# Running one chunk's sparse attention and finish beside the next chunk's projections in a two-group attention layer

## The chip, the cores and the metric

The kernel runs on one Trainium2 chip, on eight cores. Each core computes one batch element, and the cores exchange nothing. A core has five engines that each work through a list of their own in order and wait for one another by semaphores: PE (matrix multiplies into eight PSUM banks), ACT (exponentials, logarithms and copies), DVE (elementwise work and sums), POOL (small masks, and here also the issue of the weight loads) and SP (issue of the other DMA transfers). The metric is device time in microseconds (us) of the slowest core; lower is better.

## The reference

One layer with two groups of eight heads that share one input projection. Group A selects for each query the 256 best keys by an indexer and attends to these by softmax; group B is stick-breaking attention. Both are gated, joined and projected back.

```python
def reference(x, norm_gain, w_in, q_norm_gain, k_norm_gain, rel_bias, w_out):
    h = rms_norm(x, norm_gain[layer])
    proj = jnp.einsum('bld,dp->blp', h, w_in[layer])          # L = 2048, D = 1024, P = 5200
    q_a, k_a, v_a, g_a, q_i, k_i, w_i, q_b, k_b, v_b, g_b = split_columns(proj)
    # q_a, k_a: rms_norm per head of 64
    o_a = dsa_sparse_attention(q_a, k_a, v_a, q_i, k_i, w_i, rel_bias) * jax.nn.silu(g_a)
    o_b = stick_breaking_attention(q_b, k_b, v_b) * jax.nn.silu(g_b)
    x = x + jnp.einsum('blm,md->bld', jnp.concatenate([o_a, o_b], axis=-1), w_out[layer])

# sparse attention: score[t,s] = sum_i w[t,i] * relu(q_idx[t,i] . k_idx[s])   (16 index heads of 64)
#   keep the 256 largest s <= t; softmax(q.k / 8 + bias(t - s)) over them, times v
# stick-breaking: z = q.k / 8;  A[t,s] = sigmoid(z) * prod_{s<j<t} (1 - sigmoid(z[t,j])), s < t; times v
```

## The kernel before

A core works through its 2048 tokens in four chunks of 512, one after the other, each in four query tiles of 128. The keys and values of all chunks so far stay in SBUF. Each operation is written down in a Python list per engine as it is called, and the engine runs its list in that order; a wait is added where an operation reads or overwrites what another engine or a DMA has still to finish. So the order of the calls is the order on every engine.

A chunk c has these stages:

- **Norm** (`emit_norm`, line 418): four x tiles are loaded by SP into two buffers `xt`, normalized, transposed on PE and written as `hTc` (features by tokens).
- **First projections** (`emit_proj1`, line 452): index keys `kTi`, index weights `ws`, and eight groups for the index queries `qTi`. A group is eight matmuls of 128x512 over the 1024 features.
- **Second projections** (`gen_proj2`, line 469): eight weight slabs, four groups each, for `kTa`, `Va`, `kTb`, `Vb`, `qTa`, `qTb` and the two halves of the gate `sg`; 32 steps.
- **Indexer and bisection** (`gen_index_bisect`, line 519), for the query tiles in two pairs. An index step takes one index head: for each stretch of up to 512 keys and each tile of the pair a matmul into bank 1 or 2, a relu on ACT into one of three buffers (`R32`, line 541), and a multiply-add on DVE into `score` (line 552). That is 2(c+1) such tiles a step, 16 steps a pair. Then 22 steps of bisection: for each of the two tiles one pass of DVE over the scores counts those above a threshold (line 589), and small operations move the threshold. At the end a mask row is made (line 621), transposed on PE and copied into `maskT`.
- **Stick-breaking attention** (`gen_attnB`, line 653): one step per head and key tile, 8(4c+4) + 3 in all. A step has a score matmul (line 677), two ACT operations, a second score matmul and a triangular one (lines 689, 691), an exponential (704), the value matmuls (714) and four updates of `accB` on DVE (727). The diagonal tiles pass through POOL as well.
- **Sparse attention** (`gen_attnA`, line 743): one step per head and key tile, 8(4c+4) + 2 in all: score matmul (761), exponential (783), product with `maskT` (789), value matmuls (800).
- **Finish** (`emit_finish`, line 825): the gated outputs `mixed` are transposed into `hTc`, multiplied by the two slabs of `w_out`, added to x (loaded again by SP, line 842) and stored.

The order of a chunk is norm, first projections, then two streams mixed step by step, then sparse attention, then finish. The two streams are the indexer with bisection on one side, and second projections followed by stick-breaking on the other. `run_interleaved` (line 860) always takes the next step of the stream that has done the smaller share of its given total; the totals fix the mix.

Weights come by slabs of 1024 x 512 as bf16 (1 MB in SBUF). `load_slab` (line 339) is issued by POOL and uses the two slab buffers in turn, over all stages, so that the load of one slab can run under the groups of the one ahead; it may not start before the last matmul that reads the buffer's old content.

Of the kernel before, what the change touches and what calls it, by code (L numbers as in the profile page):

```python
# [214 lines left out]
def build(L=2048, niter=22, dbg=False):  # L215
    NT = L // 128
    NCH = L // 512
# [61 lines left out]
    junk = sb("junk", [128, 1024], BF16)  # L279
    NP32 = 6  # L280
# [137 lines left out]
    def emit_norm(c):  # L418
        for j in range(4):
# [20 lines left out]
            for c8 in range(8):  # L440
# [11 lines left out]
    def emit_proj1(c):  # L452
# [3 lines left out]
        evac_copy(kTi[:, tok0:tok0 + 512], bk[:], [bkey], [("kTi", c)])  # L456
        for j in range(4):
# [4 lines left out]
        S.alias([("qTi", f8) for f8 in range(8)], ["mixed"])  # L462
        for half in range(2):
            sl, sk = load_slab([(0, 2048 + 512 * half, 512)])
            for f in range(4):
                bk, bkey = fm_matmuls(sl, sk, f)
                evac_copy(qTi[:, 4 * half + f, :], bk[:], [bkey], [("qTi", 4 * half + f)])

    def gen_proj2(c):
# [8 lines left out]
        sl, sk = load_slab([(0, 512, 512)])  # L478
# [4 lines left out]
        sl, sk = load_slab([(0, 1024, 512)])  # L483
# [5 lines left out]
        sl, sk = load_slab([(0, 3664, 512)])  # L489
# [4 lines left out]
        sl, sk = load_slab([(0, 4176, 512)])  # L494
# [448 lines left out]
```

How the kernel before makes its waits and increments, by code:

```python
    def emit(self, engine_obj, eng, sems):  # L134
        waited = {}
        for op in self.ops[eng]:
            for d in op.deps:
                s, v = d.tok_sem, d.tok_val
                if waited.get(s, 0) >= v:
                    continue
                engine_obj.wait_ge(sems[s], v)
                waited[s] = v
            ins = op.fn(engine_obj)
            if op.is_dma:
                ins.then_inc(sems[op.tok_sem], 16)
            elif op.needed:
                ins.then_inc(sems[op.tok_sem], 1)
        if eng == "sp":
            for op in self.final_wait_ops:
                s, v = op.tok_sem, op.tok_val
                if waited.get(s, 0) >= v:
                    continue
                engine_obj.wait_ge(sems[s], v)
                waited[s] = v
```

## Time and profile before

| | us |
|---|---|
| median of 3 runs (2607.59 to 2614.98) | 2614.13 |
| profiled execution, time | 2603.61 |
| profiled execution, span of its slowest core | 2602.1 |
| sparse attention of chunk 2 (span from its start) | 93.7 |
| finish, norm and first projections up to chunk 3's first index step | 81.3 |
| second projections of chunk 3, with index steps | 175 |
| the rest of stick-breaking of chunk 3, with indexer and bisection | 562 |

The profile shows one execution on the slowest of the eight cores. Its page gives the busy time of each engine, the chain of work that ended last and the costliest groups of instructions. Other views give the busy time by stretch, the instructions in order of time, or all instructions of one line with their durations. "PEclk" is the granted TensorE clock as a share of its higher level (2.4 GHz); 0.50 is its lower level (1.2 GHz). An entry such as `x8` says how many instructions a row stands for; the brackets at a row's end give the idle time of the engine ahead of it and what ended it. A busy time of PE is modelled at its end, so a busy PE need not be at its peak.

### The profile page before, as it was taken

Reading aid. Unit: us, or ns where it says so; the run is one execution under the profiler, and the core shown is the slowest. Engines: PE = TensorE matmul, PEld = TensorE weight load, DVE = VectorE, ACT = ScalarE, POOL = GpSimd, SP = SyncE. Lnnn points to the kernel's source line nnn. Section 1 sums busy time; section 2 is a strip of 40 time slices with the busy share of each in tenths; the row PEclk is TensorE's granted clock in tenths of the full one; section 3 lists DMA queues with packets and bytes.
Section 4 is the critical chain, followed back from the end, with each engine's and each line's share of the span. In section 5 each row is a group of like instructions: output and inputs, shape, how many; then the busy total and the mean of one; then the engine's idle time right before and its main releaser. Section 6 shows DMA issues by size and latency. Waiting matters only on the chain.

```text
span 2602.1 us, 32147 instructions; the slowest of 8 cores (2581.1 to 2602.1 us)
## 1 busy us (share of the span) xinstructions
PE 1598.3 (61%) x7143; PEld 582.6 (22%) x7143; DVE 1564.3 (60%) x3997; ACT 1230.4 (47%) x2706; POOL 168.2 (6%) x337
## 2 busy tenths in 40 slices
PE   1855547666556557666664577577755666554796
PEld 0322222221112222122111123222211211111332
DVE  1472523495697325587568966245699566799553
ACT  1434513346446234355663466144544666444672
POOL 0002100000110000000000000000000000000000
PEclk9985568865555677665555555787755555555556
DMA  5540254410002253300000020542200000000201
GB/s 105 81 65 1 33 118 65 65 17 1 1 1 33 66 101 49 49 1 1 1 1 1 1 33 1 128 69 35 33 1 1 1 1 1 1 1 1 33 1 57
DMA packets 73121, 81.56 MB, mean 31 GB/s; under 512 B 15423, under 2 KB 66664, under 8 KB 72808
## 3 DMA queue, kind: packets, MB, share of 16 engines
q0 software_dynamic: 62400, 51.52, 13.6%
q1 hardware_dynamic: 10536, 28.00, 3.5%
q8 instruction: 65, 1.06, 0.2%
q14 instruction: 120, 0.98, 0.1%
HBM read 122.61 MB, written 9.97 MB: 51 GB/s over the span
## 4 chain that ended last, share of the span: by engine, by line
PE 31%; DVE 24%; issue 19%; ACT 17%; DMA 6%; POOL 1%; DVEq 1%; ACTq 1%; SPq 0%; POOLq 0%
PE B L363 8%; DVE accB L727 7%; DVE maskrow L589 6%; PE B L537 5%; ACT p L544 4%; PE B L372 4%; DMA xt<-x 3%; PE B L761 3%; PE B L691 3%; ACT p L680 3%; ACT p L681 3%; DVE score L552 3%; DMA slab<-w_in 2%; PE B L800 2%; ACT p L704 2%
## 5 line engine op out<-in xcount | busy, mean ns | idle before, releaser
L552 DVE SCALAR_TENSOR_TENSOR score<-p,ws,score 128x512 f32<-128x512 f32 (+3 forms) x570 | 356.0, 680 | 197.8 <-ACT p L544 194.5
L589 DVE TENSOR_SCALAR_CACHE_REDUCE maskrow<-score,bis 128x384 bf16<-128x384 f32 (+13 forms) x308 | 442.5, 1474 | 0.1
L537 PE MATMUL B<-kTi,qTi 64*128 64x512 bf16 (+2 forms) x608 | 258.1, 466 | 175.0 <-ACT p L544 167.7
L727 DVE SCALAR_TENSOR_TENSOR accB<-accB,gsb,B 128x64 f32<-128x64 f32 x960 | 268.5, 280 | 160.8 <-PE B L714 54.3
L544 ACT ACTIVATE p<-B 128x512 f32<-128x512 f32 (+2 forms) x608 | 308.1, 540 | 103.2 <-PE B L537 77.4
L689 PE MATMUL B<-qTb,kTb 64*128 64x512 bf16 (+1 forms) x320 | 167.1, 522 | 259.0 <-ACT p L704 252.8
L691 PE MATMUL B<-p,negtri_s 128*128 128x512 bf16 (+1 forms) x320 | 167.5, 523 | 229.6 <-POOL p L684 122.3
L702 ACT ACTIVATE gsb<-B 128x4 f32<-128x4 f32 (+3 forms) x288 | 49.7, 173 | 532.9 <-DVE accB L727 369.4
L363 PE MATMUL B<-hTc,slab 128*128 128x512 bf16 x800 | 240.8, 464 | 40.6 <-DMA slab<-w_in 34.8
L681 ACT ACTIVATE p<-p 128x512 bf16<-128x512 f32 (+1 forms) x320 | 180.9, 565 | 36.7 <-ACT p L680 0.8
L704 ACT ACTIVATE p<-B 128x512 bf16<-128x512 f32 (+1 forms) x320 | 169.6, 530 | 27.1 <-PE B L691 26.4
L761 PE MATMUL B<-qTa,kTa 64*128 64x512 bf16 (+1 forms) x320 | 170.2, 534 | 17.8 <-ACT p L783 17.8
L680 ACT ACTIVATE p<-B 128x512 f32<-128x512 f32 (+1 forms) x320 | 171.8, 537 | 2.9
L677 PE MATMUL B<-qTb,kTb 64*128 64x512 bf16 (+1 forms) x320 | 172.1, 538 | 0.0
L783 ACT ACTIVATE p<-B,b_s 128x512 bf16<-128x512 f32 (+3 forms) x256 | 154.1, 603 | 32.9 <-PE B L761 18.2
L789 DVE TENSOR_TENSOR p<-p,maskT 128x512 bf16<-128x512 bf16 (+1 forms) x320 | 121.0, 382 | 76.4 <-PE B L761 38.6
L372 PE MATMUL B<-slab,hTc 128*128 128x512 bf16 (+1 forms) x640 | 144.0, 379 | 17.5 <-DVE maskrow L589 10.1
L800 PE MATMUL B<-Va,p 128*128 128x65 bf16 x1088 | 114.3, 238 | 39.5 <-DVE p L789 36.1
L537 PEld LDWEIGHTS B<-kTi,qTi 64*128 64x128 bf16 x608 | 51.4, 99 | 369.6 <-issue 365.1
L363 PEld LDWEIGHTS B<-hTc,slab 128*128 128x128 bf16 x800 | 86.7, 113 | 170.7 <-issue 116.4
L714 PE MATMUL B<-Vb,p 128*128 128x64 bf16 x1088 | 115.5, 238 | 3.8 <-POOL p L706 2.8
L691 PEld LDWEIGHTS B<-p,negtri_s 128*128 128x128 bf16 x320 | 33.2, 104 | 370.7 <-issue 370.6
(83 smaller groups left out, 1573.5 us busy)
## 6 DMA issues: line engine op xcount, KB each, us to landing
slab<-w_in POOLq DMA_DIRECT2D x40, 1024.0 KB, 8.4
xt<-x SPq DMA_DIRECT2D x32, 512.0 KB, 4.5
slab<-w_out POOLq DMA_DIRECT2D x8, 1024.0 KB, 11.5
out<-xt SPq DMA_DIRECT2D x16, 512.0 KB, 2.9
scr<-scr SPq DMA_DIRECT2D x1, 1536.0 KB, 15.4
slab<-w_in POOLq DMA_DIRECT2D x8, 128.0 KB, 5.4
btab<-scr SPq DMA_DIRECT2D x2, 512.0 KB, 12.5
slab<-w_in POOLq DMA_DIRECT2D x4, 32.0 KB, 4.6
```

The source lines that it names most:

```text
L363: S.pe(lambda e, c8=c8, bk=bk, sl=sl, c0=c0: e.matmul(out=bk[0:ncols_feat, :], lhsT=sl[:, c8, c0:c0 + ncols_feat], rhs=hTc[:, c8, :], star ...
L372: S.pe(lambda e, c8=c8, bk=bk, sl=sl: e.matmul(out=bk[:, 0:ncols], lhsT=hTc[:, c8, j * 128:(j + 1) * 128], rhs=sl[:, c8, col0:col0 + ncols ...
L537: S.pe(lambda e, bk=bk, f8=f8, base=base, scn=scn, w=w, j=j: e.matmul(out=bk[:, 0:w], lhsT=qTi[base:base + 64, f8, j * 128:(j + 1) * 128], ...
L544: S.act(lambda e, bk=bk, r=r, w=w: e.activation(out=r[:, 0:w], in_=bk[:, 0:w], func=AF.Relu), reads=[bkey], writes=[rk])
L552: S.dve(lambda e, dst=dst, r=r, w=w, j=j, hh=hh: e.scalar_tensor_tensor(out=dst, in0=r[:, 0:w], scalar=ws[:, j, hh:hh + 1], in1=dst, op0=A ...
L589: S.dve(lambda e, sc_t=score[b], Si=Si, b=b, mr=maskrow[b]: e.tensor_scalar(out=mr[:, 0:Si], in0=sc_t[:, 0:Si], scalar1=bis[:, b, 3:4], sc ...
L680: S.act(lambda e: e.activation(out=e1[:, 0:w], in_=zb[:, 0:w], func=AF.Exp), reads=[zkey], writes=[e1k])
L681: S.act(lambda e: e.activation(out=SP[:, 0:w], in_=e1[:, 0:w], func=AF.Ln, bias=1.0, scale=1.0), reads=[e1k], writes=[SPk])
L691: S.pe(lambda e: e.matmul(out=lb[:, 0:w], lhsT=negtri[:], rhs=SP[:, 0:w], start=False, stop=True), reads=[SPk, "negtri"], writes=[lkey])
L704: S.act(lambda e: e.activation(out=Ap[:, 0:w], in_=lb[:, 0:w], func=AF.Exp), reads=[lkey], writes=[Apk])
L727: S.dve(lambda e, jj=jj: e.scalar_tensor_tensor(out=accB[:, jj, h, :], in0=accB[:, jj, h, :], scalar=gsb[:, gb, jj:jj + 1], in1=pbk[:, jj ...
L761: S.pe(lambda e: e.matmul(out=sbk[:, 0:w], lhsT=kTa[base:base + 64, f, a * 128:(a + 1) * 128], rhs=qTa[base:base + 64, f, i0 * 128:512], s ...
```

## The change

The chunk loop now makes one region per chunk. After the norm, which stands alone, two streams are mixed: first projections followed by indexer and bisection of chunk c on one side; sparse attention and finish of chunk c-1, then second projections and stick-breaking of chunk c on the other. The last chunk's sparse attention and finish follow behind the loop. The indexer of chunk c may not be written before the last step of sparse attention of chunk c-1 has been; until then its stream takes empty steps, which count as done in the mix. The finish waits in the same way for the first projections.

The stages that now stand beside each other get buffers of their own, and others give up space for it. `mixed` no longer shares memory with `qTi`; the finish transposes into a new `mixedT` through bank 3 and uses banks 4 and 5. The bias table `btab` becomes bf16 (loaded in four pieces through f32 buffers). The relu buffers go from three to two, the two mask rows become one, and the counts of the bisection write their by-product as 8-bit into a relu buffer. Slabs no longer alternate: the first projections use slab 0, the second projections slab 1, and the finish takes one of `w_out` into each.

```diff
-    maskrow = [sb("maskrow0", [128, L], BF16), sb("maskrow1", [128, L], BF16)]
+    maskrow1 = sb("maskrow0", [128, L], BF16)
+    maskrow = [maskrow1, maskrow1]
...
-    def load_slab(pieces, src=None):
+    def load_slab(pieces, src=None, slot=0):
...
-        i = slab_ctr[0] % 2
-        slab_ctr[0] += 1
+        i = slot
...
-    R32 = p32[0:3]
-    E32 = p32[3:5]
+    R32 = p32[0:2]
+    E32 = p32[2:4]
...
     def gen_proj2(c):
...
-        sl, sk = load_slab([(0, 512, 512)])
+        sl, sk = load_slab([(0, 512, 512)], slot=1)
...
-                    ri = rctr[0] % 3
+                    ri = rctr[0] % 2
...
-                    S.dve(lambda e, sc_t=score[b], Si=Si, b=b, mr=maskrow[b]: e.tensor_scalar(
-                        out=mr[:, 0:Si], in0=sc_t[:, 0:Si], scalar1=bis[:, b, 3:4], scalar2=None,
+                    S.dve(lambda e, sc_t=score[b], Si=Si, b=b, jk=R32[b][:].bitcast(mybir.dt.uint8): e.tensor_scalar(
+                        out=jk[:, 0:Si], in0=sc_t[:, 0:Si], scalar1=bis[:, b, 3:4], scalar2=None,
...
             for j in (2 * jp, 2 * jp + 1):
                 i = 4 * c + j
+                if c >= 1:
+                    while ("A", c - 1) not in flags:
+                        yield
...
+        if c + 1 < NCH:
+            while ("proj1", c + 1) not in flags:
+                yield
+        wo = [load_slab([(0, 0, 512)], src=w_out, slot=0), load_slab([(0, 512, 512)], src=w_out, slot=1)]
...
+        for _ in gen_norm(c):
+            pass
+
+        def stream_d(c=c):
+            yield from gen_proj1(c)
+            yield from gen_index_bisect(c)
+
+        def stream_e(c=c):
+            if c >= 1:
+                yield from gen_attnA(c - 1)
+                yield from gen_finish(c - 1)
             yield from gen_proj2(c)
             yield from gen_attnB(c)
 
-        run_interleaved([gen_index_bisect(c), chain()], [n_ib, n_b + 32])
...
+        n_d = 13 + n_ib
+        n_e = 32 + 8 * na + 3 + ((n_steps_A(c - 1) + 9) if c >= 1 else 0)
+        run_interleaved([stream_d(), stream_e()], [n_d, n_e])
```

What this does to the order shows at three places. The first is PE in chunk 2, where the second projections go from the values `Va` (tokens by features, line 372, or 377 after the change) to the keys `kTb` (line 363, or 368). Lines 537 and 547 are the index matmuls. Before:

```order
L372 MATMUL B7<-slab0,hTc 128x512 x8
L537 MATMUL B1<-kTi,qTi 128x512
L537 MATMUL B2<-kTi,qTi 128x512
L537 MATMUL B1<-kTi,qTi 128x512
L537 MATMUL B2<-kTi,qTi 128x512
L537 MATMUL B1<-kTi,qTi 128x128
L537 MATMUL B2<-kTi,qTi 128x256
L363 MATMUL B6<-hTc,slab1 128x512 x8
```

After, in the same chunk, the slab change from `kTb` to the values `Vb` and the step behind it:

```order
L368 MATMUL B7<-hTc,slab1 128x512 x8
L377 MATMUL B6<-slab1,hTc 128x512 x8
L547 MATMUL B1<-kTi,qTi 128x512
L547 MATMUL B2<-kTi,qTi 128x512
L547 MATMUL B1<-kTi,qTi 128x512
L547 MATMUL B2<-kTi,qTi 128x512
L547 MATMUL B1<-kTi,qTi 128x128
L547 MATMUL B2<-kTi,qTi 128x256
L377 MATMUL B7<-slab1,hTc 128x512 x8
```

Before, the group behind a slab change reads the other slab; now it reads the same one, and in chunk 2 it stands right behind the last group that reads the old content.

The second is PE from the end of sparse attention (lines 761 and 800; 777 and 816 after). Before, the end of chunk 2's, then finish (833, 848), norm (437), first projections (363, 372) and the first index step (537):

```order
L761 MATMUL B<-qTa,kTa 128x128
L800 MATMUL B<-Va,p_7 128x65 x3
L800 MATMUL B<-Va,p_6 128x65 x2
L800 MATMUL B<-Va,p_7 128x65
L833 MATMUL B<-ident_s,qTi 128x128 x32
L848 MATMUL B<-slab,hTc 128x512 x64
L437 MATMUL B<-ident_s,xs 128x128 x32
L363 MATMUL B<-hTc,slab 128x512 x8
L372 MATMUL B<-slab,hTc 128x16 x32
L363 MATMUL B<-hTc,slab 128x512 x64
L537 MATMUL B<-kTi,qTi 128x512 x6
```

After, the steps of chunk 2's sparse attention among which chunk 3's first projections stand:

```order
L377 MATMUL B2<-slab0,hTc 128x16 x8
L777 MATMUL B5<-qTa,kTa 128x128
L816 MATMUL B6<-Va,p16_7 128x65 x3
L777 MATMUL B4<-qTa,kTa 128x512
L816 MATMUL B6<-Va,p16_6 128x65 x2
L777 MATMUL B5<-qTa,kTa 128x512
L816 MATMUL B6<-Va,p16_7 128x65
L368 MATMUL B1<-hTc,slab0 128x512 x8
```

The finish and the index steps have moved behind the sparse attention's last step, the norm ahead of its first, and the projections' groups between its steps, here with three steps of attention between the last `ws` group and the first `qTi` group.

The third is DVE at the end of chunk 3's second bisection. Before, counts (589) and the updates of `accB` (727) in turn, up to the mask rows (621):

```order
L595 TENSOR_SCALAR bis<-bis 128x1 x2
L603 SCALAR_TENSOR_TENSOR bis<-bis 128x1 x2
L727 SCALAR_TENSOR_TENSOR accB<-accB,gsb,B 128x64 x8
L589 TENSOR_SCALAR maskrow,bis<-score,bis 128x1920
L589 TENSOR_SCALAR maskrow,bis<-score,bis 128x2048
L595 TENSOR_SCALAR bis<-bis 128x1 x2
L608 TENSOR_TENSOR bis<-bis 128x1 x2
L727 SCALAR_TENSOR_TENSOR accB<-accB,gsb,B 128x64 x8
L621 TENSOR_SCALAR maskrow<-score,bis 128x1920
```

After:

```order
L605 TENSOR_SCALAR bis<-bis 128x1 x2
L613 SCALAR_TENSOR_TENSOR bis<-bis 128x1 x2
L599 TENSOR_SCALAR p_0,bis<-score,bis 128x1920
L599 TENSOR_SCALAR p_1,bis<-score,bis 128x2048
L605 TENSOR_SCALAR bis<-bis 128x1 x2
L618 TENSOR_TENSOR bis<-bis 128x1 x2
L634 TENSOR_SCALAR maskrow<-score,bis 128x1920
```

The updates of `accB` are gone from between the last 20 counts' pairs of this chunk (8 and 15 in chunks 1 and 2): they stand further ahead.

## Rows read from the trace of the kernel before

**Rows 1.** The page: span, busy time, one group of instructions, two DMA issues.

```profile
span 2602.1 us, 32147 instructions; the slowest of 8 cores (2581.1 to 2602.1 us)
...
PE 1598.3 (61%) x7143; PEld 582.6 (22%) x7143; DVE 1564.3 (60%) x3997; ACT 1230.4 (47%) x2706; POOL 168.2 (6%) x337
...
L727 DVE SCALAR_TENSOR_TENSOR accB<-accB,gsb,B 128x64 f32<-128x64 f32 x960 | 268.5, 280 | 160.8 <-PE B L714 54.3
...
xt<-x SPq DMA_DIRECT2D x32, 512.0 KB, 4.5
...
btab<-scr SPq DMA_DIRECT2D x2, 512.0 KB, 12.5
```

**Rows 2.** Busy time by stretch (start:end length), from chunk 2's sparse attention on.

```profile
core 2: us, PE busy (x) PEld busy (x) DVE busy (x) ACT busy (x) POOL busy (x), PEclk, DMA share, GB/s
1526.00:1619.70 93.70, 79.56 (x435) 30.53 (x432) 57.70 (x201) 70.19 (x145) 0.09 (x1) 0.50 0.14 24
1619.70:1701.00 81.30, 44.08 (x232) 21.35 (x232) 18.91 (x43) 14.88 (x38) 5.25 (x6) 0.74 0.56 120
1701.00:1876.00 175.00, 132.69 (x394) 42.05 (x392) 90.69 (x151) 87.64 (x168) 6.42 (x8) 0.77 0.28 43
1876.00:2438.00 562.00, 316.01 (x1468) 108.71 (x1468) 436.93 (x963) 289.29 (x641) 29.26 (x69) 0.50 0.00 1
2253.00:2411.00 158.00, 75.99 (x391) 28.22 (x391) 143.79 (x313) 65.24 (x153) 6.81 (x16) 0.50 0.00 1
```

**Rows 3.** Sums over three such stretches: finishes 0-2, norms 1-3, sparse attention 0-2.

```profile
sum 117.30, PE 69.31 PEld 30.77 DVE 28.39 ACT 6.14 POOL 3.31; mean PE 23.10 PEld 10.26 DVE 9.46 ACT 2.05 POOL 1.10
...
sum 81.80, PE 21.86 PEld 13.58 DVE 19.75 ACT 31.34 POOL 7.92; mean PE 7.29 PEld 4.53 DVE 6.58 ACT 10.45 POOL 2.64
...
sum 199.40, PE 152.40 PEld 59.22 DVE 131.41 ACT 142.54 POOL 2.09; mean PE 50.80 PEld 19.74 DVE 43.80 ACT 47.51 POOL 0.70
```

**Rows 4.** The slab loads' line: count, who waited for it, time to landing.

```profile
L346 POOL DMA_DIRECT2D slab<-w_in x52: 873/873/1246, 1.6 to 1842.8; - x52
...
  PE B L363: 34.8, 6
...
DMA to landing us min/median/max: 3.4/8.3/24.6
```

**Rows 5.** In order of time, chunk 1: start, length, engine, line, operation.

```profile
500.63 3.62 PE L363 MATMUL B<-hTc,slab 128*128 128x512 bf16 x8
...
504.83 0.89 POOL L346 DMA_DIRECT2D slab<-w_in  x1 [0.52 <-PE B L363]
...
513.27 9.76 PE L363 MATMUL B<-hTc,slab 128*128 128x512 bf16 x32 [7.60 <-DMA slab<-w_in]
```

**Rows 6.** In order of time, PE, first projections of chunk 1.

```profile
395.36 7.07 PE L363 MATMUL B<-hTc,slab 128*128 128x512 bf16 x32
```

**Rows 7.** In order of time, DVE, one index step of chunk 3.

```profile
2138.23 5.57 DVE L552 SCALAR_TENSOR_TENSOR score<-p,ws,score 128x512 f32<-128x512 f32 x8 [3.53 <-ACT p L544]
```

**Rows 8.** In order of time, PE, first matmuls of two stick-breaking steps.

```profile
2420.88 0.61 PE L677 MATMUL B<-qTb,kTb 64*128 64x512 bf16 x1
...
2423.76 0.61 PE L677 MATMUL B<-qTb,kTb 64*128 64x512 bf16 x1
```

**Rows 9.** The counts of chunk 3's second bisection: shortest/median/longest ns, first and last start.

```profile
L589 DVE TENSOR_SCALAR_CACHE_REDUCE maskrow<-score,bis x44: 2201/2274/2344, 2253.7 to 2413.5; 128x1920 bf16<-128x1920 f32 x22, 128x2048 bf16<-128x2048 f32 x22
```

**Rows 10.** In order of time, ACT, first and last operation of norm 0.

```profile
43.25 1.06 ACT L424 ACTIVATE junk<-xt 128x1024 bf16<-128x1024 f32 x1 [32.21 <-DMA xt<-x]
...
60.62 2.17 ACT L448 ACTIVATE hTc<-B,gain_s 128x128 bf16<-128x128 bf16 x8 [4.38 <-PE B L437]
```

**Rows 11.** In order of time, DVE, a threshold without a count, chunk 3.

```profile
2432.30 1.28 DVE L621 TENSOR_SCALAR maskrow<-score,bis 128x2048 bf16<-128x2048 f32 x1
```

More of the change, by code:

```diff
@@ L332, in build @@
     for r in range(2):
-        src = bass.AP(tensor=scr2_t, offset=128 * (r + 1), ap=[[8 * 384 - 1, 128], [384, 8], [1, 128]])
-        S.dma(lambda e, r=r, src=src: e.dma_start(out=btab[:, :, r, :], in_=src),
-              reads=["scr2"], writes=[("btab", r)], sem="c_btab%d" % r)
+        for hq in range(2):
+            stg = p32[2 + hq]
+            src = bass.AP(tensor=scr2_t, offset=128 * (r + 1) + hq * 4 * 384,
+                          ap=[[8 * 384 - 1, 128], [384, 4], [1, 128]])
+            S.dma(lambda e, stg=stg, src=src: e.dma_start(out=stg[:, :].rearrange("p (h t) -> p h t", h=4), in_=src),
+                  reads=["scr2"], writes=[("p32", 2 + hq)], sem="c_btab%d%d" % (r, hq))
+            S.dve(lambda e, stg=stg, r=r, hq=hq: e.tensor_copy(
+                out=btab[:, 4 * hq:4 * hq + 4, r, :], in_=stg[:, :].rearrange("p (h t) -> p h t", h=4)),
+                reads=[("p32", 2 + hq)], writes=[("btab", r)])
     slab_ctr = [0]
-    def load_slab(pieces, src=None):
+    def load_slab(pieces, src=None, slot=0):
         if src is None:
             src = w_in
-        i = slab_ctr[0] % 2
-        slab_ctr[0] += 1
+        i = slot
         key = ("slab", i)
@@ L409, in build @@
     out_ops = []
-    R32 = p32[0:3]
-    E32 = p32[3:5]
+    flags = set()
+    R32 = p32[0:2]
+    E32 = p32[2:4]
     SPt = p16[0:2]
@@ L461, in emit_proj1 @@
                   reads=[bkey], writes=[("ws", j)])
-        S.alias([("qTi", f8) for f8 in range(8)], ["mixed"])
+            yield
         for half in range(2):
@@ L642, in gen_index_bisect @@
                 i = 4 * c + j
+                if c >= 1:
+                    while ("A", c - 1) not in flags:
+                        yield
                 if 128 * (i + 1) <= TOPK:
@@ L845, in emit_finish @@
                 sl, sk = wo[half]
-                bk, bkey = proj_bank()
+                bi = 4 + half
+                bk, bkey = banks[bi], "B%d" % bi
                 for c8 in range(8):
                     S.pe(lambda e, c8=c8, bk=bk, sl=sl, jj=jj: e.matmul(
-                        out=bk[:], lhsT=hTc[:, c8, jj * 128:(jj + 1) * 128], rhs=sl[:, c8, :],
+                        out=bk[:], lhsT=mixedT[:, c8, jj * 128:(jj + 1) * 128], rhs=sl[:, c8, :],
                         start=(c8 == 0), stop=(c8 == 7)),
-                        reads=[sk, ("hTc", c8)], writes=[bkey])
+                        reads=[sk, ("mixedT", c8)], writes=[bkey])
                 S.dve(lambda e, bk=bk, sl_=sl_, half=half: e.tensor_tensor(
@@ L858, in emit_finish @@
             out_ops.append(o)
+            yield
     def run_interleaved(gens, totals):
@@ L884, in mark, with n_steps_A @@
         marks.append((name, {e: len(S.ops[e]) for e in S.ENGS}))
+    def n_steps_A(c):
+        return 8 * (4 * c + 4) + 2
     for c in range(NCH):
-        mark("norm%d" % c)
-        emit_norm(c)
-        mark("proj1_%d" % c)
-        emit_proj1(c)
-        mark("X%d" % c)
+        mark("R%d" % c)
         na = 4 * c + 4
-        n_b = 8 * na + 3
         n_ib = 2 * (16 + 2 + niter) + sum(((4 * c + j) // 8 + 1) for j in range(4))
-        def chain(c=c):
+        for _ in gen_norm(c):
[4 more added lines that the diff above has]
+        def stream_e(c=c):
+            if c >= 1:
+                yield from gen_attnA(c - 1)
+                yield from gen_finish(c - 1)
             yield from gen_proj2(c)
             yield from gen_attnB(c)
-        run_interleaved([gen_index_bisect(c), chain()], [n_ib, n_b + 32])
-        S.alias(["mixed"], [("qTi", f8) for f8 in range(8)])
-        mark("A%d" % c)
-        for _ in gen_attnA(c):
-            pass
-        mark("fin%d" % c)
-        emit_finish(c)
+        n_d = 13 + n_ib
+        n_e = 32 + 8 * na + 3 + ((n_steps_A(c - 1) + 9) if c >= 1 else 0)
+        run_interleaved([stream_d(), stream_e()], [n_d, n_e])
+    mark("tailA")
+    for _ in gen_attnA(NCH - 1):
+        pass
+    mark("tailF")
+    for _ in gen_finish(NCH - 1):
+        pass
     mark("end")
```

60 lines of the change are left out of this document (33 added, 27 removed).

## The prediction

> **What bounds the kernel now.** I read the page first [rows 1]: PE 61% and DVE 60% busy, no engine near full, so the time is set by waits between engines, stage by stage. Then the stretches by stage [rows 2]. For chunk 3 the order of time is: sparse attention of chunk 2 (93.7 us), then finish 2, norm 3 and the first projections (81.3 together), second projections beside the first indexer half (175), stick-breaking beside the rest of indexer and bisection (562). In the two long stretches DVE is busy 52% and 78%, PE 76% and 56%. The second projections run at clock 0.77, the attention stretches at 0.50, the lower of the two levels (1.2 GHz). The finish moves little: 69 us of PE work in 117.3 us over three chunks [rows 3]; the rest is waiting for transposes and x loads.
>
> Three paces are needed below. An index step of chunk 3 is eight tiles, 5.57 us on DVE, 0.70 each [rows 7]; so 2.8 us in chunk 1, 4.2 in chunk 2, 1.4 in chunk 0. A stick-breaking step that only waits for itself takes 2423.76 - 2420.88 = 2.9 us [rows 8], of which DVE's four updates are 4 x 0.28 = 1.12 us [rows 1]. In bisection 2 of chunk 3, 44 counts start from 2253.7 to 2413.5, 7.4 us per pair [rows 9], with 1.85 stick-breaking steps per pair by the order; DVE is busy in 143.8 us of the 158 from 2253 to 2411 [rows 2]. There DVE is all but the bound and a stick-breaking step costs 1.12 us instead of 2.9.
>
> **The change part by part.** Terms are on the profiled execution's 2603.6 us.
>
> *a. One slab for the second projections.* The largest term, and no part of the title. Before, slabs alternate, so a load runs under the four matmul groups of the slab ahead. After, all eight loads of a chunk go to slab 1; each waits for the last matmul of the slab before, and PE, in order, stands at the next group until it has landed. A load takes 8.3 us in the median [rows 4]. Where one was exposed before, PE ended a group at 500.63 + 3.62 = 504.25 and began the next slab at 513.27 [rows 5]: 9.0 us per gap. Only what stands on PE between the two groups can fill it, and the order shows that: an index step in 3 of 8 gaps in chunk 1, in none of 8 in chunk 2, in 4 of 8 in chunk 3. So 72 - 3 x 2.8 = 63.6, 72, and 72 - 4 x 5.57 = 49.7 us. Chunk 0 has seven loads on slab 1 and two on slab 0 that now wait: three gaps with one group of 1.8 us [rows 6] between (7.2 each), two with two index steps (6.2), one with one (7.6), two empty (9.0), one behind another load (2): 61.6. Together 247; less the 34.8 us that PE waits for slabs already [rows 4], less 12 for relu'd tiles that DVE works off in the gaps: **+200** (ends 90 and 240). The Trainium skill's page "DMA: Bandwidth & Descriptors" (Anatomy of one DMA) fits 2.0 us plus bytes/436e3 to such a load, an estimated 4.4 us for 1 MB; with it the term would be near half. The median of 8.3 us decides against it here.
>
> *b. First projections under sparse attention.* They use slab 0 alone, so the two loads of each chunk wait likewise, with two or three attention steps between, of 93.7 us / 98 steps [rows 2], about 1 us: 6 to 7 us each, six loads: **+41** (20 to 45).
>
> *c. Clock in the second projections.* After the exposed gap a slab's 32 matmuls took 9.76 us [rows 5], where 32 in one piece took 7.07 [rows 6]. Nine slabs in chunk 0 at +2.7 give 24. In chunks 1 to 3 a group costs about 1.8 / 0.77 = 2.3 us; at the lower level 3.6 [rows 5], so at most 96 x 1.3 = 125 more. **+40** (0 to 149), nearer to the low end, because index matmuls and groups still alternate as they do now. The Trainium skill's page "TensorE: Matmul & The Clock Gate" (HAM oscillation) tells of a kernel whose matmuls wait for a DMA in each tile and so start every tile at the lower clock; that rule speaks against this change. By it the sum would be at the upper end, which is a rival below; the 9.76 us agree in part.
>
> *d. What sparse attention covers.* The guard at the head of the indexer holds its stream until all of the sparse attention has been written out; the steps it spins away are counted as done. So the attention runs beside the first projections' 13 steps alone. PE is idle in 47 of its 199.4 us [rows 3]; if these took up all of the projections' work, 48 us would go; if nothing fits and their 27 groups run at 3.6 instead of 1.8 us, 49 are added. **0** (-48 to +49): the attention steps are in order on PE at the low clock, and each waits for its own exponentials.
>
> *e. Norm.* Its first x loads now stand ahead of the finish's in SP's queue and land early. Norm 0 with its loads there took 43.25 to 62.8 [rows 10], 19.6 us; three norms take 81.8 [rows 3]: **-23** (-26 to -10).
>
> *f. Finish beside index steps.* Its PE work costs what it did. Each of the nine later rows waits for an x load, 4.5 us [rows 1], because SP issues it behind the output of the row ahead. DVE stands at the addition meanwhile, with index accumulations queued behind it. An index step stands ahead of it in five of nine, 5 x 4.5: **-22** (0 to -117, all of [rows 3]).
>
> *g. Balance of the two streams.* Spun steps make the index stream run late: 8, 15 and 20 bisection steps of chunks 1 to 3 come after stick-breaking has ended. Bisection alone is no slower for DVE, but 4, 9 and 13 stick-breaking steps move from beside it to the second indexer half, where each costs 2.9 instead of 1.12 us: 26 x 1.78 = **+46** (0 to 80).
>
> *h. Fewer buffers.* Two relu buffers instead of three, over 608 index tiles: 0 to 0.1 us each, **+18** (0 to 60), since a tile's relu and sum just fit twice 0.70. One mask row: the second of a pair waits for the first's transposes, six pairs, 0 to 2.9 us: **+8** (0 to 17). The bias table by four staged loads on SP ahead of the x loads: 0 to 12.5 us [rows 1], **+5**. Counts now write 8-bit; no row shows that. A threshold without a sum runs 1.28 us for 2048 columns [rows 11] against 2.34 for a count [rows 9], both writing bf16, so the sum sets the pace, not the output type: 0 (ends: as fast as the threshold, 308 counts less some 200 us; or as slow as a score update, 0.70 / 512, plus 80).
>
> The last sparse attention and finish stay bare as they are. **Sum**: 200 + 41 + 40 + 0 - 23 - 22 + 46 + 18 + 8 + 5 = +313, 2917 us on the profiled execution; it lies 10.5 us under the median 2614.1, which gives 2927; I say **2920**.
>
> **The rivals.** *Gaps half filled*: DVE's sums and the bisections take half of each gap, the clock holds. Then a is 94, b 20, c 0: 2760. For it: in chunks 0 and 1 bisection steps stand beside some gaps. Against it: DVE's evacuations wait for the same PE groups in order. *Clock down throughout*: c 149 and d +49, 3085. For it the 0.50 of the attention stretches; against it 0.77 with waits already inside. *Faster*: the loads land before PE wants them. With a at -35, b and c 0, and all else as taken, the sum is -3, a tie: that is the point from which it decides, and each microsecond of gap over 39 loads adds 39 us. If besides the finish hides whole (-117) and the projections fit the idle PE (-48), it is -146: 2468. For it: every stage moved is mostly idle. Against it: the order leaves no work to lie in the gaps of chunk 2.
>
> **How the numbers follow.** Forecast 0.62, half filled 0.14, clock down 0.10, faster 0.10, tie 0.04. The measurement can tell 0.3%, 8 us, from no change. Faster 0.10, within it 0.04, slower 0.86. The range 2700 to 3050 takes in the forecast's bounds and the half-filled case, and leaves out faster, tie and half of clock down, 0.19.
>
> **What would show it.** Right: PE's second-projection groups wait for slab loads some 200 us in all, in pieces of 6 to 9 us; the index matmuls begin only after the last sparse-attention matmul of the chunk before; the chunks end with bisection alone on DVE. Wrong: slab waits under 100 us would break a; a clock of 0.5 in the second projections would mean the third case; a second-projection stretch of chunk 3 no longer than its present 175 us would break the whole forecast.

## The result, and the profile after

The changed kernel takes **2991.1 us** (median of 10 runs, 2983.95 to 2992.8) against 2613.3 us (10 runs): a ratio of **1.1444** [1.1422, 1.1465], slower by 378 us. The forecast was 2920 (2700 to 3050) and slower.

The page of the profiled execution comes first, for [rows 1]: span, busy time, then the chain that ended last by engine and by line, and the two groups of matmuls that read a slab.

```profile
span 2996.1 us, 32165 instructions; the slowest of 8 cores (2971.5 to 2996.1 us)
...
PE 1633.5 (55%) x7143; PEld 586.6 (20%) x7143; DVE 1583.0 (53%) x4001; ACT 1238.6 (41%) x2706; POOL 167.4 (6%) x337
...
PE 31%; DVE 19%; issue 18%; ACT 17%; DMA 13%; POOL 1%; DVEq 1%; ACTq 1%; SPq 0%; POOLq 0%
DMA slab<-w_in 11%; PE B L368 8%; PE B L377 5%; DVE accB L743 5%; ACT p L554 4%; DVE score L562 4%; DVE p L599 3%; ACT p L697 3%; PE B L547 3%; PE B L707 3%; ACT p L696 3%; PE B L777 3%; ACT p L720 2%; PE B L816 2%; PE B L873 2%
...
L368 PE MATMUL B<-hTc,slab 128*128 128x512 bf16 x800 | 267.7, 500 | 190.0 <-DMA slab<-w_in 187.2
...
L377 PE MATMUL B<-slab,hTc 128*128 128x512 bf16 (+1 forms) x640 | 163.6, 415 | 125.7 <-DMA slab<-w_in 106.1
```

The same two groups before (lines 363 and 372 there; busy time, mean ns, idle time ahead):

```profile
L363 PE MATMUL B<-hTc,slab 128*128 128x512 bf16 x800 | 240.8, 464 | 40.6 <-DMA slab<-w_in 34.8
...
L372 PE MATMUL B<-slab,hTc 128*128 128x512 bf16 (+1 forms) x640 | 144.0, 379 | 17.5 <-DVE maskrow L589 10.1
```

The engines do the same work (DVE 1583 us against 1564, PE 1634 against 1598) in a span that is 394 us longer. Now 11% of the chain, some 330 us, is waiting for slab loads; before it was 2%.

The stretches of chunk 3, for [rows 2]: sparse attention of chunk 2 with the first projections, finish 2, second projections, the rest of stick-breaking; then three parts of that last one (bisection 1, second indexer half, bisection 2; stick-breaking steps stand beside each). After them the sum over the three norms, for [rows 3].

```profile
core 2: us, PE busy (x) PEld busy (x) DVE busy (x) ACT busy (x) POOL busy (x), PEclk, DMA share, GB/s
1803.30:1924.40 121.10, 90.77 (x523) 35.65 (x522) 59.87 (x201) 70.67 (x146) 3.50 (x4) 0.64 0.23 36
1924.40:1975.00 50.60, 34.24 (x129) 13.07 (x128) 23.04 (x45) 14.96 (x29) 0.00 (x0) 0.65 0.16 52
1975.00:2197.00 222.00, 126.26 (x363) 40.08 (x361) 72.90 (x114) 73.98 (x137) 7.00 (x8) 0.71 0.27 45
2197.00:2834.00 637.00, 321.48 (x1475) 109.61 (x1473) 449.76 (x976) 296.50 (x649) 30.22 (x70) 0.50 0.02 4
2228.70:2425.00 196.30, 111.73 (x573) 41.60 (x571) 153.48 (x379) 95.08 (x226) 13.62 (x32) 0.50 0.00 1
2459.70:2676.60 216.90, 139.65 (x524) 39.37 (x521) 123.42 (x268) 137.12 (x287) 9.79 (x23) 0.50 0.00 1
2706.50:2823.90 117.40, 5.25 (x34) 2.58 (x34) 114.47 (x188) 4.13 (x14) 4.96 (x10) 0.50 0.11 18
...
sum 53.10, PE 12.20 PEld 9.37 DVE 18.52 ACT 26.17 POOL 2.83; mean PE 4.07 PEld 3.12 DVE 6.17 ACT 8.72 POOL 0.94
```

Second projections: 222 us where 175 stood; the rest: 637 where 562 stood. In the 117 us of bisection 2 PE works 5 us: DVE bisects all but alone. Who waited for slab loads, for [rows 4] (us, times), and the time to landing:

```profile
  PE B L368: 187.2, 23
  PE B L377: 106.1, 14
...
DMA to landing us min/median/max: 2.7/8.2/23.9
```

Together 293.3 us in 37 waits; before it was 36. One such slab in order of time, chunk 1, for [rows 5, 6] (start, length, engine, line, operation, in brackets the idle time ahead):

```profile
509.68 0.37 PE L547 MATMUL B<-kTi,qTi 64*128 64x256 bf16 x1 [0.23 <-ACT p L554]
517.00 6.29 PE L377 MATMUL B<-slab,hTc 128*128 128x512 bf16 x16 [6.96 <-DMA slab<-w_in]
...
525.13 1.90 PE L377 MATMUL B<-slab,hTc 128*128 128x512 bf16 x8
526.97 0.60 PE L547 MATMUL B<-kTi,qTi 64*128 64x512 bf16 x2
...
529.05 1.90 PE L377 MATMUL B<-slab,hTc 128*128 128x512 bf16 x8
539.73 3.45 PE L368 MATMUL B<-hTc,slab 128*128 128x512 bf16 x8 [8.78 <-DMA slab<-w_in]
```

PE stands 7 and 8.8 us, the first matmuls behind the gap run near the lower clock (3.45 us for eight, granted clock 0.54 in that stretch), the later ones shown at the higher (1.90 us, clock 1.00).

Three groups of instructions (busy, mean ns | idle before, and what ended it): relu of an index tile, the score update, the mask transposes.

```profile
L554 ACT ACTIVATE p<-B 128x512 f32<-128x512 f32 (+2 forms) x608 | 317.3, 541 | 296.0 <-PE B L547 167.5 <-DVE score L562 116.4 <-DVE score L558 4.2
L562 DVE SCALAR_TENSOR_TENSOR score<-p,ws,score 128x512 f32<-128x512 f32 (+3 forms) x570 | 370.6, 683 | 284.6 <-ACT p L554 268.3 <-DVE score L562 6.1 <-ACT gsb L718 0.6
L642 PE MATMUL B<-ident_s,maskrow 128*128 128x128 bf16 x133 | 18.0, 306 | 216.1 <-DVE maskrow L634 209.9 <-ACT maskT L647 6.2
```

PE's 210 us ahead of the mask transposes (8 us before) are mostly the chunk ends with bisection alone.

### The profile page after: what moved, and what is told of

Same layout as the page of the kernel before. It is cut to its first block, busy times and chain, and to the rows that moved or that the text cites. A ratio compares the mean times of both kernels' runs of the same rounds, so it can differ in the third digit from the quotient of the medians.

```text
span 2996.1 us, 32165 instructions; the slowest of 8 cores (2971.5 to 2996.1 us)
## 1 busy us (share of the span) xinstructions
PE 1633.5 (55%) x7143; PEld 586.6 (20%) x7143; DVE 1583.0 (53%) x4001; ACT 1238.6 (41%) x2706; POOL 167.4 (6%) x337
## 3 DMA queue, kind: packets, MB, share of 16 engines
HBM read 122.61 MB, written 9.97 MB: 44 GB/s over the span
## 4 chain that ended last, share of the span: by engine, by line
PE 31%; DVE 19%; issue 18%; ACT 17%; DMA 13%; POOL 1%; DVEq 1%; ACTq 1%; SPq 0%; POOLq 0%
DMA slab<-w_in 11%; PE B L368 8%; PE B L377 5%; DVE accB L743 5%; ACT p L554 4%; DVE score L562 4%; DVE p L599 3%; ACT p L697 3%; PE B L547 3%; PE B L707 3%; ACT p L696 3%; PE B L777 3%; ACT p L720 2%; PE B L816 2%; PE B L873 2%
## 5 line engine op out<-in xcount | busy, mean ns | idle before, releaser
L562 DVE SCALAR_TENSOR_TENSOR score<-p,ws,score 128x512 f32<-128x512 f32 (+3 forms) x570 | 370.6, 683 | 284.6 <-ACT p L554 268.3
L599 DVE TENSOR_SCALAR_CACHE_REDUCE p<-score,bis 128x384 uint8<-128x384 f32 (+13 forms) x308 | 442.8, 1475 | 0.4 <-DVE bis L613 0.3
L554 ACT ACTIVATE p<-B 128x512 f32<-128x512 f32 (+2 forms) x608 | 317.3, 541 | 296.0 <-PE B L547 167.5
L547 PE MATMUL B<-kTi,qTi 64*128 64x512 bf16 (+2 forms) x608 | 266.6, 478 | 195.0 <-ACT p L554 190.4
L368 PE MATMUL B<-hTc,slab 128*128 128x512 bf16 x800 | 267.7, 500 | 190.0 <-DMA slab<-w_in 187.2
L377 PE MATMUL B<-slab,hTc 128*128 128x512 bf16 (+1 forms) x640 | 163.6, 415 | 125.7 <-DMA slab<-w_in 106.1
L777 PE MATMUL B<-qTa,kTa 64*128 64x512 bf16 (+1 forms) x320 | 159.8, 502 | 15.4 <-ACT p L799 15.0
L642 PE MATMUL B<-ident_s,maskrow 128*128 128x128 bf16 x133 | 18.0, 306 | 216.1 <-DVE maskrow L634 209.9
L792 ACT ACTIVATE p<-p,b_s 128x128 bf16<-128x128 f32 x248 | 89.1, 395 | 77.3 <-DVE p L788 72.9
```

The costliest lines, as they stand in the source:

```text
L368: S.pe(lambda e, c8=c8, bk=bk, sl=sl, c0=c0: e.matmul(out=bk[0:ncols_feat, :], lhsT=sl[:, c8, c0:c0 + ncols_feat], rhs=hTc[:, c8, :], star ...
L377: S.pe(lambda e, c8=c8, bk=bk, sl=sl: e.matmul(out=bk[:, 0:ncols], lhsT=hTc[:, c8, j * 128:(j + 1) * 128], rhs=sl[:, c8, col0:col0 + ncols ...
L547: S.pe(lambda e, bk=bk, f8=f8, base=base, scn=scn, w=w, j=j: e.matmul(out=bk[:, 0:w], lhsT=qTi[base:base + 64, f8, j * 128:(j + 1) * 128], ...
L554: S.act(lambda e, bk=bk, r=r, w=w: e.activation(out=r[:, 0:w], in_=bk[:, 0:w], func=AF.Relu), reads=[bkey], writes=[rk])
L562: S.dve(lambda e, dst=dst, r=r, w=w, j=j, hh=hh: e.scalar_tensor_tensor(out=dst, in0=r[:, 0:w], scalar=ws[:, j, hh:hh + 1], in1=dst, op0=A ...
L599: S.dve(lambda e, sc_t=score[b], Si=Si, b=b, jk=R32[b][:].bitcast(mybir.dt.uint8): e.tensor_scalar(out=jk[:, 0:Si], in0=sc_t[:, 0:Si], sca ...
```

## The experiments

The theory: the 378 us are mostly the slab assignment (terms a to c), the rest the balance of the streams (g) and smaller terms. The rivals: the slab waits lie beside other waits and their removal gives back only part; the longer stretches behind the projections come from the relu buffers, not from the balance.

**1. Two slabs in the second projections of chunks 1 to 3.** Chunk 0 and the first projections stay on one.

```diff
+        def slot2():
+            i = 1 if c == 0 else nsl[0] % 2
+            nsl[0] += 1
+            return i
-        sl, sk = load_slab([(0, 512, 512)], slot=1)
+        sl, sk = load_slab([(0, 512, 512)], slot=slot2())
...
```

> The changed kernel with one edit: from chunk 1 on the second projections take slab 0 and slab 1 in turn again (chunk 0 and everything else as changed). Theory (term a): the gaps in which PE waits for a slab in chunks 1 to 3's second projections, 75 + 73 + 49 = 197 us in the trace after, go to under 25 us, and the matmuls of lines 368 and 377 get some 30 us cheaper as the clock stays up: 2780 to 2820 us. Rival (gaps half filled): other work took place in them, so only half comes back, 2890 or more. Rival (the mix of the streams is the cause): no more than 50 us comes back.

Measured: 2828.96 us, 1.0813 [1.0781, 1.0845] of before; 162 us given back. Nearer to the theory than to the rival, short of its range by 9 us. PE still waits 156 us for slabs: 108 for the loads that stay on one slab here, those of chunk 0 and of the first projections (105 in the changed kernel), and 48 in the edited projections, where I had expected under 25. (Their gaps in the trace after are 75 + 65 + 49 = 189 us by chunk; the 73 above is too high.)

**2. The slab assignment alone, in the kernel before.**

```diff
-    def load_slab(pieces, src=None):
+    def load_slab(pieces, src=None, slot=0):
-        i = slab_ctr[0] % 2
-        slab_ctr[0] += 1
+        i = slot
-        sl, sk = load_slab([(0, 512, 512)])
+        sl, sk = load_slab([(0, 512, 512)], slot=1)
...
```

> The kernel before with the slab assignment of the change alone: second projections on slab 1, first projections on slab 0, finish one each; order of work as before. Theory: eight gaps of 9 us per chunk less the index steps that stand in them (about 185 us over four chunks, after what was waited for already) and two gaps per chunk in the bare first projections (+14 each, 57), and 40 us of clock: 2890 us (2830 to 2930). Rival (gaps half filled): 2750.

Measured: 2866.2 us, 1.096 [1.0926, 1.0995]: **+252 us** with no stage moved. Two thirds of the slowdown need nothing of what the change is named for. The projections' matmuls in that run:

```profile
L362 PE MATMUL B<-hTc,slab 128*128 128x512 bf16 x800 | 263.2, 498 | 175.7 <-DMA slab<-w_in 173.0 <-ACT hTc L447 2.7
...
L371 PE MATMUL B<-slab,hTc 128*128 128x512 bf16 (+1 forms) x640 | 166.5, 421 | 119.4 <-DMA slab<-w_in 106.5 <-DVE bis L594 8.9 <-DVE ws L458 2.4
```

Waits of 279.5 us against 36 are +243; busy 429.7 us against 384.8 (240.8 + 144.0 before) is +45, the clock's share. The sum, 288, is 36 above the measured 252: by this sum that much of it lay beside other waits.

**3. Streams balanced in two stages, one slab as in the change.** First projections run beside sparse attention to its end, then index and bisection beside the rest with totals of their own, so that no spun steps count.

```diff
+        if c >= 1:
+            run_interleaved([gen_proj1(c), gen_attnA(c - 1)], [13, n_steps_A(c - 1)])
+            run_interleaved([gen_index_bisect(c), stream_e()], [n_ib, 9 + 32 + 8 * na + 3])
```

> The changed kernel with the empty steps taken out of the mix: sparse attention of the chunk before is mixed with the first projections alone, and then finish, second projections and stick-breaking with indexer and bisection, each mix by its own totals. One slab as changed. The prediction's term g: -46 us, 2945. The trace after has the stretches from the second projections' end to the chunk's end 21, 44 and 75 us longer than before in chunks 1 to 3; if that is all the late index stream, about -110 us, 2880. If the mix does not matter: 2990.

Measured: 2881.76 us, 1.1012 [1.0973, 1.1051]: 109 us given back, where the prediction's g was 46: about what the stretches behind the second projections had lengthened by. The waits of the mask transposes for DVE are down to 5 us.

**4. The guard at the head of the indexer removed**, so that index steps run beside sparse attention.

```diff
-                if c >= 1:
-                    while ("A", c - 1) not in flags:
-                        yield
```

> The changed kernel without the guard at the head of the indexer (the guard ahead of the mask rows stays): index steps now stand beside the sparse attention of the chunk before, no steps are spun away. If stages mixed on in-order engines mostly add up, only the late bisection and some of the fill of the gaps change: 2900 to 2970 us. If sparse attention's idle engines can really take the index steps (DVE is busy in 131 of its 199 us, PE in 152), some 100 us more go: 2790 to 2850.

Measured: 2878.72 us, 1.1006 [1.0969, 1.1042]: 112 us given back, between the two expectations, so it did not tell them apart; without the guard no steps are spun away, so it takes in the balance too. Slabs still held PE for 322 us in it.

**5. All slabs alternate in the changed kernel.** Chunk 0's first projections stand ahead of the streams, as before.

```diff
-        i = slot
+        i = slab_ctr[0] % 2
+        slab_ctr[0] += 1
...
+        if c == 0:
+            for _ in gen_proj1(c):
+                pass
```

> The changed kernel with all slab loads alternating between the two slabs, as before the change; for that chunk 0's first projections are written out ahead of its two streams, as before. If the slab assignment costs in the changed kernel what it cost alone (+252 us), this takes 2991 - 252 = 2740 us (2710 to 2780) and the projections' matmuls wait for slabs under 60 us. If the 162 us of the run that alternated in the second projections of chunks 1 to 3 are nearly all there is to win, since the gaps that are left lie beside other work, 2800 or more.

Measured: 2733.3 us, 1.0479 [1.045, 1.0508]: **258 us** given back, what the assignment cost alone within 6 us. Its waits, 75 us, are above the 60 I had expected (busy, mean ns, idle time ahead; this trace lacks a few matmuls):

```profile
L369 PE MATMUL B<-hTc,slab 128*128 128x512 bf16 x773 | 233.3, 457 | 76.9 <-DMA slab<-w_in 65.7 <-ACT hTc L455 3.9 <-DVE qTb L410 2.8
...
L378 PE MATMUL B<-slab,hTc 128*128 128x512 bf16 (+1 forms) x628 | 145.4, 383 | 15.3 <-DMA slab<-w_in 9.1 <-DVE qTb L410 1.8 <-ACT sg L525 1.5
```

**6. Alternating slabs and balanced streams**, the edits of 5 and 3.

> All slabs alternate, and in chunks 1 to 3 the two streams are run as two stages with totals of their own: first projections beside sparse attention, then index and bisection beside finish, second projections and stick-breaking. If slabs (252 us) and balance (109 us when done alone) add up: 2991 - 252 - 109 = 2630 (2600 to 2660). If the balance won 109 us mainly because it put index steps into the slab gaps, which are gone here: about 2700.

Measured: 2619.85 us, 1.0047 [1.0033, 1.0062]: another 113 us. The two add up; the gain of balance was not the filling of slab gaps. With slabs and balance put right, the moved stages and the smaller buffers all but cancel (0.5% above the kernel before).

**7. Alternating slabs and no guard**, the edits of 5 and 4.

> All slabs alternate, and the guard that holds the indexer until the sparse attention of the chunk before has been written out is gone from the indexer's head. If the two add up (252 and 112 us): 2627 (2600 to 2660). If the early index steps won by filling the slab gaps and by the late bisections alone: about 2700. Were sparse attention's idle time taken up by the index steps besides, it would come under the kernel before, 2560 to 2600.

Measured: 2575.63 us, 0.9877 [0.9851, 0.9902]: 158 us below run 5, more than the 112 of run 4, and **1.2% below the kernel before**, in the range named for index steps that use sparse attention's idle time. Run 6 has the balance without them: 44 us lie between the two.

**8. Two relu buffers in the kernel before.**

```diff
-                    ri = rctr[0] % 3
+                    ri = rctr[0] % 2
```

> The kernel before, with two relu buffers in the indexer instead of three and nothing else. The prediction's term h: +18 us, 2632 (0 to +60, 2614 to 2674). If it is larger than that, the stretches behind the second projections are longer for the buffers' sake and not for the balance of the streams; if it is 0, all of that is the balance.

Measured: 2669.62 us, 1.025 [1.0201, 1.0299]: +63 us, at the upper end of term h. The relu's group, first with three buffers (before), then with two:

```profile
L544 ACT ACTIVATE p<-B 128x512 f32<-128x512 f32 (+2 forms) x608 | 308.1, 540 | 103.2 <-PE B L537 77.4 <-DVE score L552 14.1 <-issue 0.3
```

```profile
L544 ACT ACTIVATE p<-B 128x512 f32<-128x512 f32 (+2 forms) x608 | 316.7, 541 | 168.6 <-DVE score L552 104.2 <-PE B L537 54.1 <-DVE score L548 3.2
```

ACT's wait for the score update, which frees the buffer, goes from 14 to 104 us; in the changed kernel above it is 116.

**9. Run 7 with a third relu buffer**, laid into a buffer of the norm.

```diff
-                    ri = rctr[0] % 2
+                    ri = rctr[0] % 3
-                    r, rk = R32[ri], ("p32", ri)
+                    r, rk = (R32[ri], ("p32", ri)) if ri < 2 else (xs1f, ("xs", 1))
```

> The run with alternating slabs and early index steps (2576 us), with a third relu buffer again, laid into a buffer that only the norm uses. If two relu buffers cost here what they cost in the kernel before (+63): 2513 us (2495 to 2530), some 3.5% under the kernel before. If early index steps run beside sparse attention at its pace and not at that of relu and sum, the buffer wins less there: 2545.

Measured: **2506.59 us**, 0.961 [0.9591, 0.963], the fastest of all: 69 us under run 7 and 4% under the kernel before. Its stretches of chunk 3 (sparse attention with the first projections and the first index half; finish; second projections; rest of stick-breaking):

```profile
core 7: us, PE busy (x) PEld busy (x) DVE busy (x) ACT busy (x) POOL busy (x), PEclk, DMA share, GB/s
1468.30:1692.50 224.20, 148.82 (x664) 47.59 (x664) 167.16 (x383) 135.21 (x283) 3.23 (x5) 0.57 0.10 17
1692.50:1746.40 53.90, 21.37 (x97) 9.88 (x97) 32.37 (x59) 2.05 (x2) 1.75 (x2) 0.69 0.41 102
1746.40:1834.70 88.30, 66.66 (x265) 26.42 (x266) 63.29 (x107) 24.89 (x40) 5.25 (x6) 0.92 0.54 81
1834.70:2341.20 506.50, 315.76 (x1465) 108.55 (x1465) 335.93 (x787) 290.28 (x641) 27.76 (x66) 0.50 0.00 1
```

The index half that made the second projections 175 us long [rows 2] now lies under sparse attention; they take 88 us at clock 0.92 with the end of bisection 1 beside them, and stick-breaking has only one bisection left beside it: 506 us instead of 562. Run 6 with a third relu buffer was not run; by the 49 to 69 us of runs 10, 8 and 9 an estimate for it is 2551 to 2571 us, also below the kernel before. So of the 4% only the 44 us between runs 6 and 7 can be put down to the early index steps.

**10. The changed kernel with a third relu buffer**, the edit of 9 alone.

> The changed kernel with the third relu buffer alone. If the cost adds up: 2991 - 63 = 2928 us (2915 to 2940). If slab gaps let DVE work off the tiles anyway, so that the buffer is worth less beside one slab: 2960 or more.

Measured: 2942.48 us, 1.1283 [1.1263, 1.1303]: 49 us given back, 2 us above the first range and nearer to it than to the second.

**11. Run 6 with sparse attention ahead of the first projections.**

```diff
-            run_interleaved([gen_proj1(c), gen_attnA(c - 1)], [13, n_steps_A(c - 1)])
+            for _ in gen_attnA(c - 1):
+                pass
+            for _ in gen_proj1(c):
+                pass
```

> The run with alternating slabs and even balance (2620 us), with sparse attention of the chunk before written out ahead of the first projections instead of beside them; the finish still lies beside the index steps. The difference is the prediction's term d. At 0, as predicted: 2620 (within 10). If the attention's idle PE takes the projections up: 2620 + 48 = 2668. If the projections run slower beside attention than alone: 2600 or less.

Measured: 2618.91 us, 1.0038 [1.0025, 1.0052]: 1 us below run 6, so d is 0 within the noise. The stretch of chunk 3 in run 6, then its two parts here:

```profile
1539.60:1657.70 118.10, 99.11 (x537) 38.57 (x538) 60.60 (x204) 72.87 (x155) 2.63 (x3) 0.64 0.18 28
```

```profile
1540.80:1634.70 93.90, 79.50 (x435) 30.71 (x435) 56.85 (x196) 71.81 (x152) 0.00 (x0) 0.50 0.04 8
1634.70:1660.70 26.00, 21.16 (x102) 8.99 (x103) 4.23 (x12) 2.39 (x4) 1.75 (x2) 0.78 0.58 82
```

118.1 us beside each other, 93.9 + 26.0 = 119.9 one after the other: PE is idle 19 us in both. Thirteen steps of projections among a hundred of attention do not fill PE's idle time.

**12. Run 6 with the finish alone** between the first projections and the index steps.

```diff
+            for _ in gen_finish(c - 1):
+                pass
         def stream_e(c=c):
-            if c >= 1:
-                yield from gen_finish(c - 1)
```

> The run with alternating slabs and even balance (2620 us), with the finish of the chunk before alone between the first projections and the index steps instead of beside the index steps. The difference is the prediction's term f. At -22, as predicted: 2642 (2630 to 2650). If the finish is hidden whole: 2620 + 117 less the last row's share = 2700 or more. If nothing of it is hidden: 2620.

Measured: 2670.92 us, 1.0239 [1.021, 1.0268]: 51 us above run 6. In this kernel the finish beside index steps is worth 51 us of its 117.

## Why the prediction was right, and which terms were mis-sized

The direction, the mechanism and the main term held; the sum of 313 was 65 us short of the measured 378. What each term measured, in us (the runs differ in more than one term, so the rows need not add up exactly):

| term | forecast | measured | by |
|---|---|---|---|
| a, b, c: one slab, its clock | 281 | 258 (alone 252) | runs 5, 2 |
| d: under sparse attention | 0 | +1 | runs 6, 11 |
| e: norm | -23 | -29 (81.8 to 53.1) | [rows 3], profile after |
| f: finish | -22 | -51 (slabs and balance as in run 6) | runs 6, 12 |
| g: balance | 46 | 113 (109 with one slab) | runs 6, 3 |
| h: two relu buffers | 18 | 49 (alone 63; in run 7's kernel 69) | runs 10, 8, 9 |
| mask row, bias table, what is left | 13 | 37 | 378 less the rest |

**Slabs.** The three signs for it came, and none of the three against it: waits of 293 us (36 + 200 + 41 = 277 forecast); index matmuls only from 1926.2 on in chunk 3, where the last sparse-attention matmuls end; bisection alone at the chunk ends; second projections of chunk 3 at 222 us. Most gaps (28 of 37) are of 6.9 to 9.2 us, as the 9.0 of [rows 5] and the order without filling work had led to expect. In chunk 0 and the second projections of chunks 1 to 3 they sum to 60, 75, 65 and 49 us, where term a had 62, 64, 72 and 50; those of term b to 45, where it had 41. The closeness of 281 to 258 is in part luck: the added waits (257) and the added matmul time (46) come to 303, and 45 of it lay beside other waits, where a took off 12. The Trainium skill's page "DMA: Bandwidth & Descriptors" (Anatomy of one DMA) gives an estimated 4.4 us for such a load; the median here is 8.2 us, and the term measured goes with the trace. The estimate counts the 1 MB that the load writes as bf16; `w_in` is f32 in HBM, so the load reads 2 MB (48 such loads make up most of the 122.61 MB that the page of the profile gives as read from HBM). Whether that explains the difference was not tested.

**Clock.** The matmuls of the projections grew from 384.8 to 431.3 us (267.7 + 163.6), +46 where c said 40; PEclk in the second projections of chunk 3 went from 0.77 to 0.71, not to 0.50. The Trainium skill's page "TensorE: Matmul & The Clock Gate" (HAM oscillation) has such a kernel start every tile at the lower clock; the trace agrees for the first group behind the gap shown (3.45 us for eight, against 1.90 for later ones). A slab has four groups, and over the whole stretch the granted clock was the 0.71.

**The balance (g) is the term that failed,** outside its ends of 0 to 80. The prediction took stick-breaking steps from beside bisection, all to the second indexer half. The steps beside bisection 1, the second indexer half and bisection 2 of chunk 3 (the first matmul of each step alone: stretch, length, its busy time on PE with the count, weight loads, clock, DMA share, GB/s), before, then after:

```profile
1881.30:2029.40 148.10, 22.35 (x39) 3.97 (x39) 0.50 0.00 1
2054.50:2234.50 180.00, 16.21 (x28) 2.85 (x28) 0.50 0.00 1
2253.70:2415.80 162.10, 22.80 (x40) 4.08 (x40) 0.50 0.00 1
```

```profile
2228.70:2425.00 196.30, 32.56 (x58) 5.91 (x58) 0.50 0.00 1
2459.70:2676.60 216.90, 22.39 (x40) 4.07 (x40) 0.50 0.00 1
2706.50:2823.90 117.40, 1.18 (x3) 0.31 (x3) 0.50 0.11 18
```

Bisection 2 lost 37 steps and 44.7 us, 1.2 us each: the 1.12 of the prediction. Of these, 18 are no longer beside bisection at all (79 before, 61 after; 13 forecast). The other 19 went to bisection 1, and there the prediction's step fails: it priced no step at that place, and they made it 48.2 us longer, 2.5 each.

The price depends on how many steps stand between two pairs of counts. Up to two, a step costs little more than its DVE work: before, DVE was 91% busy in bisection 1 (first row below), a pair with two steps took 7.5 us there (1962.74 to 1970.24), and the steps' own waits lay under the counts. After, with up to three steps a pair, DVE was only 78% busy (153.48 of 196.3 us above): a pair with two steps still took 7.5 us in four of seven (one from 2337.07 to 2344.57), one with three 11.1 to 11.5 in all six (one from 2325.93 to 2337.07). The third step costs 3.6 us, because the counts are too short to cover its waits and DVE stands until its matmuls are done. Busy time before; then what DVE waited for in bisection 1 (us, times, longest), before and after; then the update of the third step:

```profile
1885.00:2030.00 145.00, 76.03 (x392) 28.14 (x390) 132.08 (x314) 64.15 (x150) 6.80 (x16) 0.50 0.00 1
```

```profile
DVE accB L727 <- DVE accB L727: 2.8, 16, 0.2
```

```profile
DVE accB L743 <- PE B L730: 17.0, 11, 2.4
DVE accB L743 <- ACT p L720: 6.6, 4, 1.7
```

```profile
2335.72 1.43 DVE L743 SCALAR_TENSOR_TENSOR accB<-accB,gsb,B 128x64 f32<-128x64 f32 x4 [2.20 <-PE B L730]
```

By these rows chunk 3 pays 18 x 1.78 + 19 x (2.5 - 1.2) = 57 us where 23 were forecast. Runs 5 and 6, alike but for the balance, agree: the last mask transposes of chunks 1 to 3 end at 823.1, 1579.3 and 2564.3 us in run 5, at 790.1, 1521.2 and 2455.5 in run 6, so the balance is worth 33, 25 and 51 us by chunk (forecast 7, 16 and 23). Why chunk 1 pays 33 was not taken apart. The second indexer half grew by 36.9 us, but that is not the balance alone: with two relu buffers in the kernel before it takes 193 us instead of 180 (run 8, 2105.3 to 2298.2), so 13 belong to h.

**Relu buffers (h).** The bounds of 0 to 0.1 us per tile held at the upper end (63 us / 608 = 0.10); the chosen 18 did not. "A tile's relu and sum just fit" left out that the buffer comes free only when DVE, in order, has done the sum; [rows 7] shows DVE's pace, not ACT's wait, which went from 14 to 104 us in run 8.

**Norm and finish.** The norm (e) came at -29, just past its end of -26. **Finish (f)** came at -51 instead of -22, within its range: the step that counted five covered x loads and nothing else was too narrow. What else of the finish is covered was not tried. Nor was the 37 us rest taken apart: one mask row and the bias table (13 forecast) were not run alone, and terms overlap, as run 2 shows.

**The rivals.** Half-filled gaps (2760) fall with the 293 us of waits, clock down throughout (3085) with 0.71. The faster case needed loads that land in time and a finish hidden whole. With slabs that alternate the moved stages, their balance and the smaller buffers still cost 4.8% (run 5); the first kernel here below the one before is that with index steps beside sparse attention (run 7).

## What to carry to other kernels

Before moving the stages of a pipeline, price what the change takes away to make room: here one slab instead of two and two relu buffers instead of three cost 307 us (258 + 49), more than twice the whole finish (117). When two streams are mixed on engines that work in order, look at which stretches the mix is even in: a step costs little more than its own work (1.2 us) as long as the other stream's work covers its waits, and 3.6 for the step whose waits it no longer covers. And measure each pair of stages, because idle engines alone do not tell: the finish beside index steps gave 51 us and index steps beside sparse attention 44, but first projections beside sparse attention 0, although PE is idle there.

## What was unexpected of the hardware

Second projections without index matmuls between them run at clock 0.92 (run 9) instead of 0.77 [rows 2]. In run 7, where they lie likewise, the matmuls of all projections take 340 us (212 + 128) instead of 385:

```profile
L369 PE MATMUL B<-hTc,slab 128*128 128x512 bf16 x800 | 212.1, 418 | 79.5 <-DMA slab<-w_in 63.9 <-DVE qTa L393 7.0 <-DVE qTb L410 2.8
...
L378 PE MATMUL B<-slab,hTc 128*128 128x512 bf16 (+1 forms) x640 | 128.3, 353 | 25.0 <-DMA slab<-w_in 9.5 <-DVE kTa L393 4.7 <-DVE bis L606 4.3
```

In chunk 1 PE waited 13 us for the first slab load behind the finish. The load landed after 13.9 us; its like in chunks 2 and 3 after 12.2 and 12.8, where the median is 8.2. In chunk 1 the next norm's x loads were issued while it was under way; that they slowed it was not tested:

```profile
471.11 0.87 POOL L351 DMA_DIRECT2D slab<-w_in  x1 [55.37 <-PE B L547]
...
476.36 7.06 SPq L428 DMA_DIRECT2D xt<-x  x2
...
485.19 1.44 PE L368 MATMUL B<-hTc,slab 128*128 128x512 bf16 x3 [12.96 <-DMA slab<-w_in]
```

The bisection's counts that write 8-bit take what those that write bf16 took: 1475 ns in the mean (after) against 1474 (before).
